# The first pair of an FFN in plain float32: x loaded as columns, weights unsplit, block sums on GpSimd

**Profile.** The page is one execution under the profiler, slowest core; times in us unless marked ns, Lnnn a source line. Parts: engine busy times, 40 slices in busy tenths (PEclk is TensorE's granted clock), DMA queues, the critical chain, the costliest instruction groups (busy, mean ns, idle before and its releaser), DMA issues.

```text
span 533.5 us, 8948 instructions
## 1 busy us (share of the span) xinstructions
PE 524.2 (98%) x3085; PEld 456.2 (86%) x3085; DVE 451.9 (85%) x717; ACT 375.6 (70%) x639; POOL 60.6 (11%) x102
## 2 busy tenths in 40 slices
PE   8999999999999999999999999999999999999995
PEld 6998888888889879998888788899888888888894
DVE  6898999999999884877788756779899999999975
ACT  6866677667677574767997864676577776776754
POOL 1002000000000300442532102000000000000015
PEclk9999999999999999999999999999999999999999
DMA  9877656587565546567635254427655676555602
GB/s 266 313 237 246 181 177 213 177 255 236 177 215 179 178 115 208 161 214 250 238 118 199 79 165 152 158 80 238 215 186 169 218 236 218 173 167 168 219 2 79
DMA packets 69965, 99.68 MB, mean 187 GB/s; under 512 B 1941, under 2 KB 55393, under 8 KB 69938
## 3 DMA queue, kind: packets, MB, share of 16 engines
q1 hardware_dynamic: 68336, 94.48, 54.7%
q0 software_dynamic: 1456, 4.59, 2.6%
q10 hardware_dynamic: 146, 0.27, 0.1%
HBM read 98.27 MB, written 1.06 MB: 186 GB/s over the span
## 4 chain that ended last, share of the span: by engine, by line
PE 87%; ACT 5%; DMA 3%; DVE 2%; issue 1%; SPq 1%; POOL 0%; POOLq 0%; ACTq 0%; DVEq 0%
PE bank L2093 22%; PE bank L2119 15%; PE bank L1946 12%; PE bank L2096 11%; PE bank L1948 11%; PE bank L1947 11%; DMA raw<-in_w_in 2%; ACT decay L1110 1%; ACT w_hi L724 1%; PE bank L2199 1%; DMA x<-in_x 1%; SPq L448 1%; ACT xbc L1128 1%; PE bank L2388 1%; DVE w_lo L1286 0%
## 5 line engine op out<-in xcount | busy, mean ns | idle before, releaser
L1286 DVE TENSOR_TENSOR w_lo<-raw,w_hi 128x1024 fp32r<-128x1024 f32 x126 | 153.8, 1224 | 30.6 <-ACT w_hi L724 30.2
L724 ACT ACTIVATE w_hi<-raw 128x1024 fp32r<-128x1024 f32 x126 | 130.5, 1052 | 14.3 <-PE bank L1948 10.2
L2093 PE MATMUL bank<-hT_both,w_hi 128*128 128x512 f32 x512 | 127.7, 391 | 0.1
L2093 PEld LDWEIGHTS bank<-hT_both,w_hi 128*128 128x128 f32 x512 | 93.8, 188 | 22.5 <-issue 3.1
L2096 PEld LDWEIGHTS bank<-hT_both,w_lo 128*128 128x128 f32 x512 | 69.8, 190 | 5.1
L2096 PE MATMUL bank<-hT_both,w_lo 128*128 128x256 f32 x512 | 71.4, 282 | 0.0
L909 ACT ACTIVATE conv_acc<-bank 128x512 f32<-128x512 f32 x64 | 38.4, 599 | 42.4 <-PE bank L2096 42.4
L1946 PE MATMUL bank<-w_hi,hT_both 128*128 128x512 f32 (+1 forms) x176 | 66.0, 375 | 1.3 <-DVE hT_both L1381 0.9
L1946 PE MATMUL bank<-hT_both,w_hi 128*128 128x256 f32 x224 | 63.8, 285 | 0.0
L1948 PE MATMUL bank<-w_hi,hT_both 128*128 128x512 f32 (+1 forms) x176 | 63.6, 361 | 0.0
L1947 PE MATMUL bank<-w_lo,hT_both 128*128 128x512 f32 (+1 forms) x176 | 63.5, 361 | 0.0
(11 more groups left out here) (308 smaller groups left out, 962.1 us busy)
## 6 DMA issues: line engine op xcount, KB each, us to landing
raw<-in_ffn_w SPq DMA_DIRECT2D x54, 1024.0 KB, 5.4
raw<-in_w_in SPq DMA_DIRECT2D x16, 1024.0 KB, 5.6
kv_tok<-in_ffn_w SPq DMA_DIRECT2D x10, 1024.0 KB, 6.0
raw<-in_w_out SPq DMA_DIRECT2D x6, 1024.0 KB, 4.9
x<-in_x SPq DMA_DIRECT2D x4, 256.0 KB, 3.9
kv_tok<-in_ffn_w SPq DMA_DIRECT2D x4, 256.0 KB, 5.0
z_silu<-in_ffn_w SPq DMA_DIRECT2D x4, 256.0 KB, 5.4
norm_w<-cs_heads POOLq DMA_DIRECT2D x2, 512.0 KB, 6.0
```

The costliest lines, as they stand in the source:

```text
L724: act.activation(by_tile(dst) if columns else dst, src, ACT.Copy).then_inc(hi_ready, 1)
L1286: dve.tensor_tensor(lo, src, hi, ALU.subtract).then_inc(half_ready, 1)
L2093: pe.matmul(bank[:, GU_BANK, :], w_cols(slot, k)[0], hT_both[:, k, :, :].rearrange("p j l -> p (j l)"), start=k == 0, stop=k == KD - 1, sk ...
```

**Timings so far.**

| what | value |
|---|---|
| time, median of 3 runs | 535.71 us |
| span of the profiled execution | 533.5 us |
| TensorE (PE) busy | 524.2 us, 98% |
| VectorE (DVE) busy | 451.9 us, 85% |
| ScalarE (ACT) busy | 375.6 us, 70% |
| GpSimd (POOL) busy | 60.6 us, 11% |
| DMA, mean over the span | 187 GB/s, 99.68 MB |
| one split of 128x1024: ACT hi, DVE lo | 1052 ns, 1224 ns |
| first fp32r matmul of pair 0 | starts at 9.17 us |
| first matmul of the wide loop | starts at 40.09 us |
| packets under 2 KB | 55393 of 69965 |

**Reference program.**

```python
def rms_norm(x, w):
    return x * rsqrt(mean(x * x, axis=-1) + EPS) * w
def swiglu(h, w1, w3, w2):
    return (silu(h @ w1) * (h @ w3)) @ w2

# x is 256 x 1024, w1 and w3 are 1024 x 2816, w2 is 2816 x 1024, all float32
h = rms_norm(x, ffn1_norm);  x = x + 0.5 * swiglu(h, ffn1_w1, ffn1_w3, ffn1_w2)
h = rms_norm(x, mix_norm);   proj = h @ w_in        # q, k, v, z, xBC, dt
...                                                 # attention heads and SSD heads
x = x + concatenate([attn, ssd], axis=-1) @ w_out
h = rms_norm(x, ffn2_norm);  x = x + 0.5 * swiglu(h, ffn2_w1, ffn2_w3, ffn2_w2)
return rms_norm(x, final_norm)
```

**Change tried.** The host lays out all weights anew, so that each unit of 128 partitions lies in one piece for each partition (8 KB), and x also arrives as columns (`xT`), in five blocks. Pair 0 of FFN 1 is computed from `xT` times the norm's weights, in float32, with the weights as they were loaded; the scale of each row, `rstd`, is applied after the product, in the SiLU and in the multiplication with the up part. The sums of squares for `rstd` are made from squares of the columns: VectorE adds the tiles and TensorE adds the partitions. `hT`, which pair 1 and later ones read, is made from `xT` and a broadcast of `rstd` instead of through TensorE transposes. The transposes, splits and norm broadcast of before are gone. GpSimd weighs the last block of x and makes the block sums T1 to T4 of w2 for pair 0. The weights of pair 1 are loaded ahead of w2 of pair 0. x by rows is loaded later, during FFN 1, for the residual. The SP queue starts with:

```diff
-            load_x(0, 0)
-            load_x(0, 1)
-            ...
-            for low in range(2):
-                for kind in range(2):
-                    load_rows(0, kind, low)
-            for kind in range(2):
-                load_rows(1, kind, 0)
-            load_x(1, 0)
-            load_x(1, 1)
-            for kind in range(2):
-                load_rows(1, kind, 1)
+            for j in range(3):
+                xT_load(sp, j)
+                load_rows(0, j)
+            load_rows(0, 3)
+            for b in range(2):
+                load_rows(1, b)
+            sp.dma_start(cst[:, C_ID:C_ID + P], consts[:, C_ID:C_ID + P]).then_inc(ident_loaded, 16)
+            for b in range(2, 4):
+                load_rows(1, b)
+            for j in (3, 4):
+                xT_load(sp, j)
...
-                if n == 0:
-                    w2_load(0, 0, 0, False)
-                else:
+                if n == 1:
...
                 gate_up_loads(n, 1)
                 if n == 0:
 
-                    sp.wait_ge(half_ready, 3)
+                    w2_load(0, 0, 0, False)
+                    sp.wait_ge(pair_done, 2)
```

GpSimd and VectorE at the start:

```diff
+            def first_block_sums():
+                w = w2_blocks(0, 0)
+                w2_wait(pool, 0, 0, 0)
+                pool.wait_ge(first_means, 2)
+                pool.tensor_tensor(w2_sum[:, T1:T3 + 1, :], w[:, 1:4:2, :], w[:, 0:2, :], ALU.subtract).then_inc(sum_done, 1)
+                ...
+                pool.tensor_tensor(w2_sum[:, T2, :], w[:, 3, :], w2_sum[:, T1, :], ALU.subtract).then_inc(sum_done, 1)
+                ...
+                pool.tensor_tensor(w2_sum[:, T4, :], w[:, 2, :], w2_sum[:, T2, :], ALU.subtract).then_inc(sum_done, 1)
...
+            for j, a in ((0, 0), (1, 2), (2, 4), (2, 6)):
+                first_weigh(dve, j, a, a + 2).then_inc(xT_ready, 1)
+            first_sum(0)
+            first_weigh(dve, 3, 0, 4).then_inc(xT_ready, 1)
+            first_diagonal(0)
+            first_sum(1)
+            first_h(0, 0)
+            first_h(0, 1)
+            first_h_lo(0, 0)
+            first_diagonal(1)
+            first_h_lo(0, 1)
+            for j in range(2):
+                first_h(1, j)
```

TensorE's part of pair 0:

```diff
+            def first_product(t, odd, tiles=range(KD)):
+                dst = bank[:, t, odd * 2 * P:(odd + 1) * 2 * P].rearrange("p (w c) -> p w c", w=2)
+                for k in tiles:
+                    ...
+                    last = pe.matmul(dst, xT[:, t, k, :], first_rows_w[odd][:, k // 2, :, k % 2, :], start=k == 0,
+                                     stop=k == KD - 1, skip_group_check=True)
+                return last
...
                 if n == 0:
-                    norm_transposes(0, 0)
-                    keep_clock(2)
-                    pair_product(n, 0, 0)
-                    pair_product(n, 0, 1, range(KD // 2))
-                    norm_transposes(0, 1)
-                    pair_product(n, 0, 1, range(KD // 2, KD)).then_inc(pair_done, 1)
+                    first_product(0, 0)
+                    first_product(0, 1, range(4))
+                    first_mean(0)
+                    first_product(0, 1, range(4, KD)).then_inc(pair_done, 1)
+                    first_product(1, 0, range(2))
+                    first_row_rstd(0)
+                    first_product(1, 0, range(2, 5))
+                    first_mean(1)
+                    first_product(1, 0, range(5, KD)).then_inc(pair_used, 1)
+                    first_product(1, 1, range(2))
+                    first_row_rstd(1)
+                    first_product(1, 1, range(2, KD)).then_inc(pair_done, 1)
```

More of the change, by code:

```diff
@@ L56 @@
 MIX_UNITS = MIX_HALVES // 2
-MIX_HALF0 = 4 * FI
+MIX_HALF0 = 4 * (FI - 1)
 MIX_SLOT = (4, 3, 2, 5, 0, 1)
@@ L97, in shape_constants, with by_pairs, by_row_pairs, by_first_rows @@
     return c
-def build(nc, x_in, w1s, w3s, w2s, norms, w_in, conv_w, conv_b, dt_bias, A_log, D_skip,
-          attn_norm, ssd_norm, w_out, consts, out):
+X_BLOCKS = ((0, 0, 2), (0, 2, 4), (0, 4, 8), (1, 0, 4), (1, 4, 8))
+def by_pairs(w):
+    return w.reshape(KD, P, FI, 2 * P).transpose(2, 1, 0, 3).reshape(FI * P, 2 * HALF)
+def by_row_pairs(w):
+    return w.reshape(-1, 2, P, D).transpose(0, 2, 1, 3).reshape(-1, 2 * D)
+def by_first_rows(w1, w3):
+    both = np.stack([w1[:, 0:2 * P], w3[:, 0:2 * P]]).reshape(2, KD // 2, 2, P, 2, P)
+    return both.transpose(4, 1, 3, 0, 2, 5).reshape(-1, 4 * P)
+def by_columns_of_x(x):
+    columns = x.reshape(TT, P, KD, P).transpose(0, 3, 2, 1)
+    return np.concatenate([columns[t, :, a:b, :].reshape(-1) for t, a, b in X_BLOCKS])
+def by_mixer_units(w_in, w_out):
+    rows = w_in.reshape(KD, P, D_IN)
+    units = []
+    for u in range(M_OUT // 2):
+        if by_columns(2 * u):
+            c = 3 * D_ATTN + D_SSM + CONV_ORDER[2 * u - M_CONV] * P
+            part = rows[:, :, c:c + 2 * P]
+        else:
+            c, kk = CHUNK_COL[chunk_of(2 * u)], 4 * (u % 2)
+            part = rows[kk:kk + 4, :, c:c + 512]
+        units.append(part.transpose(1, 0, 2).reshape(P, 2 * HALF))
+    by_rows = by_row_pairs(w_out).reshape(-1, P, 2 * D)
+    units += [by_rows[r // 2] for r in OUT_ROWS[::2]]
+    return np.concatenate(units)
+def build(nc, x_in, xT_in, first_norm, first_rows, w1s, w3s, w2s, norms, mixer_w, dt_w, conv_w, conv_b, dt_bias, A_log, D_skip,
+          attn_norm, ssd_norm, consts, out):
     f32, f32r = mybir.dt.float32, mybir.dt.float32r
@@ L168, in build @@
         raw_odd = kv_tok[:, :, :, :].rearrange("p j t d -> p (j t d)")
-        first_w3 = z_silu[:, :, :].rearrange("p t d -> p (t d)")
+        raw_even = z_silu[:, :, :].rearrange("p t d -> p (t d)")
+        xT_raw = [mix_w[:, 0:D], x[:, 1, :]]
+        xT_raw = [v.rearrange("p (k l) -> p k l", k=KD) for v in xT_raw]
+        xT = normed[:, :, 0:D].rearrange("p t (k l) -> p t k l", k=KD)
+        sqT = x_tok[:, :, :].rearrange("p t (k l) -> p t k l", k=KD)
+        h_rows = x[:, :, :].rearrange("p t (k l) -> p t k l", k=KD)
+        first_rows_w = [v.rearrange("p (b w k c) -> p b w k c", b=4, w=2, k=2) for v in (raw_even, raw_odd)]
         flat_m = mix_m[:, :, :].rearrange("p h l -> p (h l)")
@@ L204, in build @@
         skip16, alog16 = (small[:, j, :] for j in range(2))
-        x_loaded = [sem(f"x_loaded{j}") for j in range(2 * TT)]
+        xT_loaded = [sem(f"xT_loaded{j}") for j in range(5)]
+        first_norm_loaded = sem("first_norm_loaded")
+        x_loaded = sem("x_loaded")
         ident_loaded = sem("ident_loaded")
-        rows_loaded = [[[sem(f"rows_loaded{odd}{kind}{low}") for low in range(2)] for kind in range(2)] for odd in range(2)]
-        top_hi_ready = sem("top_hi_ready")
-        top_ready = sem("top_ready")
+        rows_loaded = [[sem(f"rows_loaded{odd}{b}") for b in range(4)] for odd in range(2)]
         zeros_ready = sem("zeros_ready")
         ones_ready = sem("ones_ready")
-        rows_cleared = sem("rows_cleared")
-        norm_spread = sem("norm_spread")
-        first_weighed = sem("first_weighed")
+        xT_ready = sem("xT_ready")
+        xT_right_ready = sem("xT_right_ready")
+        sums_of_squares = sem("sums_of_squares")
+        first_means = sem("first_means")
+        row_mean_ready = sem("row_mean_ready")
+        diagonal_ready = sem("diagonal_ready")
+        row_rstd_done = sem("row_rstd_done")
+        h_ready = sem("h_ready")
         consts_loaded = sem("consts_loaded")
@@ L219, in build @@
         mix_w_loaded = sem("mix_w_loaded")
-        norm_loaded = [sem(f"norm_loaded{n}") for n in range(4)]
+        norm_loaded = {n: sem(f"norm_loaded{n}") for n in (1, 2, 3)}
         raw_loaded = [sem(f"raw_loaded{s}") for s in range(RAW_SLOTS)]
@@ L409, in gu_parts, with pair_places, first_weigh, xT_load @@
             return gu_hi[:, odd, :], gu_lo[:, odd, :]
+        def pair_places(n, t):
+            if n == 0:
+                return normed[:, t, D:D + 2 * P], normed[:, t, D + 2 * P:D + 4 * P]
+            return z_silu[:, t, 0:2 * P], normed[:, t, 0:2 * P]
+        def first_weigh(eng, j, a, b):
+            t = X_BLOCKS[j][0]
+            eng.wait_ge(xT_loaded[j], 16)
+            return eng.tensor_tensor(xT[:, t, a:b, :], xT_raw[t][:, a:b, :],
+                                     norm_cols[:, a:b].unsqueeze(2).to_broadcast([P, b - a, P]), ALU.mult)
+        def xT_load(eng, j):
+            t, k0, k1 = X_BLOCKS[j]
+            a, size = P * P * (t * KD + k0), P * P * (k1 - k0)
+            eng.dma_start(xT_raw[t][:, k0:k1, :], xT_in[a:a + size].rearrange("(p k l) -> p k l", p=P, l=P)).then_inc(
+                xT_loaded[j], 16)
         def ffn_load(eng, n, i, kind):
@@ L503, in _ @@
                 w2_load(n, FI - 1, 0)
+                if n == 0:
+                    sp.wait_ge(hT_ready, 4)
+                    sp.dma_start(x[:, :, :], x_in.rearrange("(t p) d -> p t d", p=P)).then_inc(x_loaded, 16)
                 if n == 0:
@@ L762, in mix_hi, with first_square, first_mean, first_h_hi @@
```

(212 more changed lines are left out.)

172 lines of the change are left out of this document (44 added, 128 removed).

**Forecast.** It took TensorE to bound the kernel, with gain only at the wide loop's start: pair 0 some 2 us sooner, partly given back, leaving 1.0 us plus a little from faster DMA. Forecast 534.4 us, range 532.6 to 536.3.

**After the run.** New time over old: 1.0082, so slower.

The changed kernel took 539.95 us, the median of 4 runs (539.67 to 540.47), beside 535.73 us for the kernel before: ratio 1.0082, 95% interval 1.0067 to 1.0096. It is 4.2 us slower. The profiled execution spans 538.2 us.

What follows compares the result with a forecast made beforehand.

Steps and rivals of the forecast that it cites:

- That TensorE is the limit and the new layout brings nothing in the body: From 40 to 230 us TensorE is busy 189.76 of 190 us, DMA moving only 196 GB/s; new weight layout gains nothing there.
- That pair 0 ends at 21 to 21.7 us, 2 us sooner: Start of the kernel: without norm broadcast, transposes and splits, pair 0 ends some 2 us before the old 23.3 us.
- The float32 matmuls: Pair 0: one float32 matmul of 256 columns takes 0.43 us, so 32 take 13.8 us, against 11.3 us for old pair 0.
- The landing of the second rows near 13 us: Loads before pair 0's second rows: x as columns stands behind 2.6 MB, at 232 GB/s for 9 us, then 360 GB/s.
- That w2 lands about 21.3 us: Loads for pair 0: w2 now comes behind pair 1's weights and lands about 21.3 us, before GpSimd's block sums.
- That GpSimd needs 5.6 us: Block sums of pair 0's w2 on GpSimd: four times 512 columns at 1.40 us each, 5.6 us in all.
- the 1.3 us of splits that the prediction adds: Behind GpSimd's block sums: 1.3 us of splits, done at 28.2 us, just before TensorE wants them at 28.5.
- That VectorE is through with hT and the first weights of pair 1 at 22.3 us: Between pair 0 and pair 1: VectorE's second-row work and first weight split end at 22.3 us; pair 1 starts 1 us sooner.
- The way to the other side that the prediction named: GpSimd's sums slowed to 2 us each, or later w2, hold TensorE until 31 us: 537.2 us; chance of slower 0.14.

**Why the prediction was wrong.**

The main cause: GpSimd's block sums of w2 (T1 to T4) now run from 21.0 to 27.6 us, just while VectorE splits hT (the normalized rows as columns) and pair 1's weights from SBUF, and such a VectorE instruction stands still until the GpSimd instruction under way is nearly over. Two subtractions of 0.68 us took 2.84 and 1.76 us and one of 1.22 took 1.92, together 3.9 us longer, all on TensorE's path. With the sums cut from 512 to 32 columns (the rest left out) the kernel took 536.35 us instead of 539.95 (ratios to before 1.0015 and 1.0082), which is 3.1 us less by the medians and 3.6 by the ratios. With subtractions of the full sizes on GpSimd that nobody reads put behind the cut sums, it took 539.11 us again (1.0070). Of these 2.8 us about 0.8 are a fall of TensorE's granted clock that the changed kernel does not have; the rest comes of the occupation of GpSimd, and not of sums that are late.

The Trainium skill, "SBUF — State Buffer", section "Who interferes with whom", says that a VectorE instruction with two inputs in SBUF contends with a GpSimd instruction that reads SBUF, and its section "SBUF: two separate sides" calls the shared port pair an exclusive lock: the one that starts first holds it for its whole instruction, and the other blocks. The trace agrees but for the last 0.13 us or so: stretched subtractions ended 0.54, 0.55 and 1.09 us behind the end of the GpSimd instruction beside them (alone they take 0.68, 0.68 and 1.22 us), and a multiplication with an input in PSUM kept its 0.47 us.

Point by point:

- That TensorE is the limit and the new layout brings nothing in the body: nearly right. The wide loop started 5.27 us later, the last update of x only 4.62 us later (532.32 instead of 527.70): 0.65 us came back, 0.3 of it near 278 us, where TensorE had waited 0.2 us for VectorE before and no longer does.
- That pair 0 ends at 21 to 21.7 us, 2 us sooner: right in kind, too large. TensorE's last matmul of it ended at 22.1 us, 1.2 us sooner; in the profiles of the four variants that have the same pair 0 it ended at 21.5 to 22.0 us. The float32 matmuls cost about what was said (0.43 to 0.45 us each), but the first four, from 4.67 to 7.7 us, took about 3 us instead of 1.7, and TensorE then waited 1.0 us for the next weights. The landing of the second rows near 13 us does not follow from the prediction's own rates, which with 2.6 MB ahead and 0.5 MB of x give about 12 us; the profile has the first work on them at 12.9 us.
- That w2 lands about 21.3 us: it was 21.0. With the bigger packets the rate was higher, 425 GB/s between 12 and 18 us against 366 before.
- That GpSimd needs 5.6 us: it took 6.55 us, to 27.6 us. With the 1.3 us of splits that the prediction adds this is 28.9 us, 0.4 us behind the 28.5 at which it wanted them. That did not decide: the splits of T4 waited for something else (below), and with the cut sums, done at 23.4 us, TensorE still stood still for 1.2 us ahead of the down product.
- That VectorE is through with hT and the first weights of pair 1 at 22.3 us. This is the step that failed. It put 5.6 us of GpSimd's work beside VectorE's subtractions and priced each engine as if it were alone; the delay of VectorE stood at nothing. hT's two halves were ready at 24.73 and 26.42 us, and pair 1 started at 24.88 us; with the sums cut to 32 columns it started at 22.74. So 2.1 us of the miss at this gate are the contention, and even without it pair 1 is 0.4 us sooner than before (23.13 us) and not 1 us. With the full sums back on VectorE, behind these splits, it started at 22.19 us, and the kernel took 537.37 us (1.0041), 2.2 us less than with the sums on GpSimd although VectorE had 2.6 us more to do. The way to the other side that the prediction named saw that the two engines slow each other, but charged it to GpSimd alone: sums of 2 us each that come late, 537.2 us. The price fell on VectorE, at each of its subtractions, and TensorE started the down product at 33.58 us, not 31.
- A second cause was not looked at: the new order of the instruction lists. ScalarE and VectorE now wait for the transposes of pair 0's result before they split T4, the corner of w2 and the third weight half of pair 1, and then have all of that between them and the down product. With the sums cut to 32 columns and these splits ahead of the wait as before, the kernel took 535.13 us beside 535.31 (0.9994) instead of a ratio of 1.0015, so this order costs about 1.1 us there. What it costs with the full sums was not run.

With both undone, what remains is no gain that stands clear of the noise (0.9985 to 1.0003): the wide loop then starts 0.36 us later than before though pair 1's second weight half starts 0.5 us sooner, since TensorE still waits 0.7 us for a multiplication of VectorE ahead of pair 1's third half. The earlier end of pair 0 is spent before the loop begins. That run leaves out most of the block sums; the complete kernel with the sums on VectorE has the changed order, and one with the sums on VectorE and the splits first was not run.

Moving the sums alone into the kernel before, where w2 lands at 16.4 us and VectorE has PSUM inputs or nothing to do until 21.5 us, changed nothing (535.20 beside 535.26 us).

**What to carry to other kernels.**

Before work is moved from VectorE to GpSimd, write down which VectorE instructions will run beside it. In these traces, each one that reads two operands from SBUF and comes while GpSimd is at work costs the rest of the GpSimd instruction plus its own length; instructions with an input in PSUM kept their length, and idle time costs nothing. When the first stage of a pipeline gets shorter, look at the next two stages' lists for what stands behind a wait for it: here three splits that could have run in idle time cost about 1.1 us, nearly all of the 1.2 us by which pair 0 ended sooner.

**What the runs showed of the hardware.**

- GpSimd and VectorE hold each other up instruction by instruction, in both directions: GpSimd's subtraction of 128x512 took 1.29 us with VectorE idle or reading PSUM, 1.60 in the changed kernel and 2.16 us at most; VectorE's of 128x1024 took 1.22 us alone and 3.24 at most. The GpSimd ones were of float32 from SBUF, the VectorE ones had both inputs in SBUF; VectorE's with an input in PSUM kept their length (0.47 us for 128x256).
- In the kernel's first microseconds float32 matmuls ran at about half their later pace: the four of 256 columns ahead of pair 0, which wait for no data between them, took 3.78 us together (1.10 to 4.88 us), while the granted clock of the first stretch reads 1.00 in the windows; later ones of that size took 0.43 to 0.45 us each. Why was not tested.
- In the kernel with the unread subtractions on GpSimd, TensorE was busy 2.04 us of the 4 from 28 to 32 us, with one wait of 2.0 us, and its granted clock then read 0.50 from 34 to 36 us, the lower of the two levels (1.2 and 2.4 GHz); matmuls of 256 columns came every 0.21 us instead of 0.12, which cost 0.8 us. In the changed kernel it was busy 3.23 us of 6 from 22 to 28 us, with one wait of 2.8 us, and every stretch there reads 1.00. What decides between the two was not tested.
- Loads whose pieces are mostly of 2 to 8 KB per partition ran at 419 to 425 GB/s (9 to 18 us), where pieces mostly under 2 KB ran at 358 to 366 GB/s in the kernel before (9 to 22 us). No run separates what the new layout does to the time.
